# A trunk layer with hierarchical experts: copies, scatters, slots and row loads reworked, and regrouping transfers asked for by ScalarE

**Trace summary.** The page is one execution under the profiler, slowest core; times in us unless marked ns, Lnnn a source line. Parts: engine busy times, 40 slices in busy tenths (PEclk is TensorE's granted clock), DMA queues, the critical chain, the costliest instruction groups (busy, mean ns, idle before and its releaser), DMA issues.

```text
span 912.5 us, 13135 instructions; the slowest of 8 cores (889.4 to 912.5 us)
## 1 busy us (share of the span) xinstructions
PE 622.8 (68%) x3969; PEld 327.9 (36%) x3969; DVE 479.0 (52%) x952; ACT 302.9 (33%) x422; POOL 188.7 (21%) x271
## 2 busy tenths in 40 slices
PE   0527779968888498982881300589894899399890
PEld 0214443534435154451430300355441454144340
DVE  2527666855687256771676430143231233258998
ACT  1501253332515125140311300233231222369883
POOL 2205302300073000700026133000000000316423
PEclk9877989978898669986795555599986899699996
DMA  8792795799058860589505937586797972835733
GB/s 170 116 180 62 193 302 136 124 157 235 14 105 104 171 148 7 104 107 188 128 36 103 221 103 122 128 248 207 190 277 172 258 282 120 312 130 170 261 125 138
DMA packets 49681, 144.95 MB, mean 159 GB/s; under 512 B 14958, under 2 KB 17534, under 8 KB 48774
## 3 DMA queue, kind: packets, MB, share of 16 engines
q1 hardware_dynamic: 40342, 95.26, 33.6%
q0 software_dynamic: 9264, 48.78, 32.7%
HBM read 137.98 MB, written 58.96 MB: 216 GB/s over the span
## 4 chain that ended last, share of the span: by engine, by line
PE 30%; DMA 29%; DVE 17%; issue 9%; POOL 5%; ACT 4%; SPq 4%; DVEq 1%; ACTq 0%; POOLq 0%
DMA arena<-arena 11%; PE pb L1139 6%; DMA arena<-xs 6%; PE pb L1160 5%; PE pb L350 5%; DMA arena<-xslot_spill 5%; DMA arena<-cw_spill 4%; PE pb L1529 3%; PE pb L394 2%; SPq L993 2%; PE pb L373 2%; POOL cw_spill L925 2%; POOL cw_spill L921 2%; DVE arena L1620 1%; PE pb L1115 1%
## 5 line engine op out<-in xcount | busy, mean ns | idle before, releaser
L350 PE MATMUL pb<-arena 128*128 128x512 bf16 x640 | 164.6, 417 | 18.4 <-DVE arena L674 3.8
L350 PEld LDWEIGHTS pb<-arena 128*128 128x128 bf16 x640 | 65.2, 105 | 105.8 <-issue 49.9
L1139 PE MATMUL pb<-arena 128*128 128x416 bf16 x512 | 96.2, 348 | 0.0
L373 PE MATMUL pb<-arena 128*128 128x128 bf16 x576 | 50.5, 242 | 54.8 <-DMA arena<-arena 33.9
L1226 DVE TENSOR_TENSOR arena<-pb,arena 128x416 f32<-128x416 f32 x32 | 18.9, 591 | 103.2 <-DMA arena<-cw_spill 49.6
L1160 PE MATMUL pb<-arena 128*128 128x512 bf16 (+1 forms) x256 | 65.7, 413 | 6.8 <-DVE arena L1204 6.8
L1139 PEld LDWEIGHTS pb<-arena 128*128 128x128 bf16 x512 | 50.8, 100 | 44.0 <-issue 5.8
L394 PE MATMUL pb<-arena 128*128 128x512 bf16 x256 | 62.2, 386 | 4.5 <-issue 2.4
L1529 PE MATMUL pb<-arena 128*128 128x512 bf16 x256 | 61.8, 385 | 0.0
L373 PEld LDWEIGHTS pb<-arena 128*128 128x128 bf16 x576 | 38.5, 109 | 62.2 <-issue 57.7
L510 ACT ACTIVATE arena<-pb,pps 128x512 f32<-128x512 f32 x32 | 22.0, 687 | 82.9 <-PE pb L350 56.7
(11 more groups left out here) (237 smaller groups left out, 1096.8 us busy)
## 6 DMA issues: line engine op xcount, KB each, us to landing
we_spill<-w_e POOLq DMA_DIRECT2D x12, 1536.0 KB, 20.5
arena<-we_spill SPq DMA_DIRECT2D x36, 512.0 KB, 12.6
arena<-xs SPq DMA_DIRECT2D x32, 512.0 KB, 14.8
y_spill<-arena SPq DMA_DIRECT2D x24, 512.0 KB, 8.8
x_spill<-arena SPq DMA_DIRECT2D x16, 512.0 KB, 25.6
arena<-x_spill SPq DMA_DIRECT2D x16, 512.0 KB, 6.0
out<-arena SPq DMA_DIRECT2D x16, 512.0 KB, 2.9
xslot_spill<-arena SPq DMA_DIRECT2D x1, 6144.0 KB, 29.3
```

The lines of the kernel that those rows point to most:

```text
L350: i_ = pe.matmul(b[:, :], slab[sl][:, dc, k * 128:(k + 1) * 128], xnT[:, dc, :], start=dc == 0, stop=dc == 7)
L373: pe.matmul(o, G[:, blk, j:j + 128], Tm[:, blk, j, :], start=j == 0, stop=False)
L1139: i_ = pe.matmul(banks[k][:, 0:WN], wgu[:, n % 5, u, dc, fc * 128:(fc + 1) * 128], xT[:, gi % 2, dc, cols], start=dc == 0, stop=dc == 7)
```

**Timings so far.**

| what | before |
|---|---|
| device time, median of 3 runs | 916.49 us (911.21 to 927.63) |
| profiled execution, its own time | 914.03 us |
| its span on the slowest core | 912.5 us |
| busy PE, DVE, ACT, POOL | 622.8, 479.0, 302.9, 188.7 us |
| queue of SyncE's transfers (q1) | 95.26 MB |
| queue of GpSimd's transfers (q0) | 48.78 MB |

**Reference program.**

```python
def hybrid_mixer(x, w_in, b_in, conf_dw_w, conf_dw_b, conf_ln_g, conf_ln_b, sc_w, sc_b, w_out, b_out):
    h = x @ w_in + b_in
    ...
    a = a_val * jax.nn.sigmoid(a_gate)
    a = causal_depthwise_conv(a, conf_dw_w, conf_dw_b)
    a = jax.nn.silu(layer_norm(a, conf_ln_g, conf_ln_b))
    s = b_gate * causal_depthwise_conv(c_gate * v, sc_w, sc_b)
    return jnp.concatenate([a, s], axis=-1) @ w_out + b_out

def hierarchical_moe(x, w_rg, b_rg, w_re, b_re, w_gate, w_up, w_down):
    ...
    g_p, g_idx = lax.top_k(g_probs, 1)
    ...
    e_p, e_idx = lax.top_k(jax.nn.softmax(e_logits, axis=-1), TOP_K_IN_GROUP)
    ...
    hidden = jax.nn.silu(hg) * hu * combine[:, :, None]
    y = jnp.einsum("nef,efd->nd", hidden, w_down)
    return y.reshape(bsz, t, d)

def reference(x, p, ...):
    x = layer_norm(x, ln_in_g, ln_in_b)
    for i in range(DEPTH):
        mix = hybrid_mixer(...)
        x = layer_norm(ALPHA * x + mix, ln1_g[i], ln1_b[i])
        r = ALPHA * x + hierarchical_moe(...)
        gate = jax.nn.sigmoid(r @ w_pg[i] + b_pg[i])
        x = layer_norm(r + gate * (p[i] @ w_pp[i]), ln2_g[i], ln2_b[i])
    return x
```

**Modification.**

- Experts 2 and 3 in order are copied to bfloat16 too; each copy is asked for in three parts over the slots, every expert with a semaphore of its own.
- ScalarE issues the regrouping transfers of g, in slots 1 to 4 in place of 0 to 3. SyncE no longer has them.
- The statistics, the shifts and the casts of the next tile's rows come two slots later, as do its row loads.
- The routing weights are computed after the ranks and, for the last tile, after the destinations; scatters of a tile are spread over four slots.
- The expert stage asks for its first rows before it waits for the scatters of the weights, for experts 3 and 4 after that, and for `pt` after the second expert.

```diff
--- before.py
+++ after.py
@@ -33,7 +33,7 @@
 CAP = 128
 NSLOT = 24 * 128 + NOV
 ARENA = 205216
-COPIED = tuple(range(4, 16))
+COPIED = tuple(range(2, 16))
 C_PW, C_T1, C_T2, CT_N = 0, 4, 76, 148
 
 PP_BIN = 0
@@ -132,7 +132,7 @@
         s = {}
         names = "pe act dve pool f_pe f_act f_dve f_pool f_ld ld_xh ld_wo ld_pps ld_con ld_row ld_tab ld_dw st_flag " \
                 "st_zero ld_ovx ld_wpg ld_wpp ld_g2 st_acc ld_pt".split()
-        for stem, n in (("cp", 4), ("ld_w", 8), ("ld_xs", 4), ("ld_r", 4), ("st_x1", 4), ("rg", 2), ("sc_x", 4), ("sc_a", 4),
+        for stem, n in (("cp", 16), ("ld_w", 8), ("ld_xs", 4), ("ld_r", 4), ("st_x1", 4), ("rg", 2), ("sc_x", 4), ("sc_a", 4),
                         ("sc_b", 4), ("ld_gu", 5), ("ld_wd", 8), ("lc_gu", 5), ("lc_wd", 8), ("ld_cb", 3), ("ld_xr", 4), ("st_y", 4), ("ld_x1r", 3),
                         ("ld_yr", 10), ("st_out", 3)):
             names += ["%s%d" % (stem, i) for i in range(n)]
@@ -582,8 +582,18 @@
                         hicast(tt - 1, sl - 2)
                     if cur:
                         side(tt, sl)
-                    if cur and tt < 3 and 1 <= sl <= 4:
-                        xcast(tt + 1, sl - 1)
+                    if cur and 1 <= sl < 5:
+                        i = sl - 1
+                        a.wait_ge(s["dve"], at("dve", ("gb", tt, i)))
+                        if tt:
+                            a.wait_ge(s["dve"], at("dve", ("gh", tt)))
+                        m0 = 8 if tt else 0
+                        for bb in range(4):
+                            a.dma_start(out=G[:, 4 * i + bb, m0:136],
+                                         in_=gb[32 * bb:32 * bb + 32, i % 2, :, m0:136]).then_inc(
+                                s["rg%d" % (i % 2)], up("rg%d" % (i % 2), (tt, i), 16))
+                    if cur and tt < 3 and 3 <= sl <= 6:
+                        xcast(tt + 1, sl - 3)
                     if prv and sl == 3:
                         split(tt - 1, 0)
                     if prv and sl == 4:
@@ -764,6 +774,9 @@
                 done(v.tensor_scalar(ovf[:], rk[:], CAP - 0.5, None, ALU.is_gt, ALU.bypass))
                 done(v.tensor_copy(ovb[:], ovf[:]), ("ovb", tt))
                 done(v.tensor_tensor(b1_[:], b1_[:], c3(rk), ALU.add))
+
+            def choose_w(tt):
+
                 v.wait_ge(s["act"], at("act", ("tg", tt)))
                 done(v.tensor_scalar(eqg[:], dg[:], -1.0, 1.0, ALU.mult, ALU.add))
                 done(v.reciprocal(eqg[:], eqg[:]))
@@ -785,7 +798,7 @@
                 done(v.tensor_tensor(cmb[:], cmb[:], eq2[:], ALU.add))
                 done(v.tensor_tensor(comb[:, tt * 4:tt * 4 + 4, :].rearrange("p j (g e) -> p j g e", g=4),
                                      ohg[:].unsqueeze(3).to_broadcast([128, 4, 4, 4]),
-                                     cmb[:].unsqueeze(2).to_broadcast([128, 4, 4, 4]), ALU.mult))
+                                     cmb[:].unsqueeze(2).to_broadcast([128, 4, 4, 4]), ALU.mult), ("cwv", tt))
 
             def choose_c(tt):
 
@@ -812,10 +825,10 @@
             v.bn_stats(sth[0:32, 0, :], xth[:, 0:512])
             done(v.bn_stats(sth[0:32, 1, :], xth[:, 512:1024]))
             v.bn_aggr(mv_in[0:32, 16, :], sth[0:32, :, :]).then_inc(s["dve"], up("dve", "mvh"))
+            v.wait_ge(s["ld_pps"], at("ld_pps", 0))
+            v.tensor_copy(idb[:], idf[:]).then_inc(s["dve"], up("dve", "idb"))
             for j in range(4):
                 xstat(0, j)
-            v.wait_ge(s["ld_pps"], at("ld_pps", 0))
-            v.tensor_copy(idb[:], idf[:]).then_inc(s["dve"], up("dve", "idb"))
             v.memset(neg2[:], -1.0)
             v.memset(br2[:], 0.0)
             v.memset(ones_b[:], 1.0)
@@ -845,8 +858,8 @@
                             taps(sl)
                     if prv and sl < 4:
                         resid(tt - 1, sl)
-                    if cur and sl < 4 and tt < 3:
-                        xstat(tt + 1, sl)
+                    if cur and 2 <= sl <= 5 and tt < 3:
+                        xstat(tt + 1, sl - 2)
                     if tt == 0 and sl == 7:
                         v.wait_ge(s["ld_tab"], at("ld_tab", 0))
                         v.wait_ge(s["ld_con"], at("ld_con", 0))
@@ -874,7 +887,9 @@
                         short(tt, sl - 4)
                     if prv and sl == 7:
                         choose_b(tt - 1)
-            choose_c(3)
+                        if tt == 4:
+                            choose_c(3)
+                        choose_w(tt - 1)
             done(v.tensor_copy(fsb[:], fsum[:]), "fsum")
             v.wait_ge(s["pe"], at("pe", "flag"))
             done(v.tensor_reduce(ftot[:], b_rk[:, 136:140], AX.X, ALU.add))
@@ -918,6 +933,7 @@
                 if tt:
                     q.wait_ge(s["sc_a%d" % j], at("sc_a%d" % j, tt - 1))
                     q.wait_ge(s["sc_b%d" % j], at("sc_b%d" % j, tt - 1))
+                q.wait_ge(s["dve"], at("dve", ("cwv", tt)))
                 q.indirect_dma_start(out=cw_dram[:, :],
                                      out_offset=bass.IndirectOffsetOnAxis(ap=dst_i[:, g, 1:2], axis=0),
                                      in_=cwv[:, g, 0:1], in_offset=None).then_inc(
@@ -942,22 +958,20 @@
             for tt in range(5):
                 cur, prv = tt < 4, tt >= 1
                 for sl in range(8):
+                    weights_in(q, tt, sl)
                     if prv and sl < 4:
                         g = (tt - 1) * 4 + sl
                         q.wait_ge(s["dve"], at("dve", ("mv1", g)))
                         power(("rs1", g), mv1[:, g, 1:2], rs1[:, g:g + 1])
-                    if cur and tt < 3 and sl < 4:
-                        rsx(tt + 1, sl)
+                    if cur and tt < 3 and 2 <= sl <= 5:
+                        rsx(tt + 1, sl - 2)
                     if cur and sl == 6:
                         q.wait_ge(s["dve"], at("dve", ("mvy", tt)))
                         power(("rsy", tt), mvy[:, :, 1], rsy[:], 4)
                         shift(("nby", tt), mvy[:, :, 0], rsy[:], nby[:], 4)
-                    if tt >= 2 and sl == 0:
-                        for j in range(4):
-                            scatter(tt - 2, j)
-                        for j in range(4):
-                            scatter_w(tt - 2, j)
-                    weights_in(q, tt, sl)
+                    if tt >= 2 and sl < 4:
+                        scatter(tt - 2, sl)
+                        scatter_w(tt - 2, sl)
             for j in range(4):
                 scatter(3, j)
             for j in range(4):
@@ -983,16 +997,6 @@
             for tt in range(5):
                 cur, prv = tt < 4, tt >= 1
                 for sl in range(8):
-                    if cur and sl < 4:
-                        i = sl
-                        sp.wait_ge(s["dve"], at("dve", ("gb", tt, i)))
-                        if tt:
-                            sp.wait_ge(s["dve"], at("dve", ("gh", tt)))
-                        m0 = 8 if tt else 0
-                        for bb in range(4):
-                            sp.dma_start(out=G[:, 4 * i + bb, m0:136],
-                                         in_=gb[32 * bb:32 * bb + 32, i % 2, :, m0:136]).then_inc(
-                                s["rg%d" % (i % 2)], up("rg%d" % (i % 2), (tt, i), 16))
                     if tt == 0 and sl < 4:
                         if sl == 0:
                             for j in range(4):
@@ -1021,7 +1025,7 @@
                             s["st_zero"], up("st_zero", 0, 16))
                         sp.dma_start(out=xs_dram[3072:3104, :], in_=zero_b[0:32, :]).then_inc(
                             s["st_zero"], up("st_zero", 0, 16))
-                    if tt < 2 and sl == 5:
+                    if tt < 2 and sl == 7:
                         for j in range(4):
                             sp.wait_ge(s["act"], at("act", ("xcb", tt + 1, j)))
                             xs_load(tt + 2, j)
@@ -1034,12 +1038,10 @@
                                 sp.wait_ge(s["dve"], at("dve", "rows2"))
                             sp.dma_start(out=R[:, j, :], in_=rows_of(xs, tt * 4 + j, HALO)).then_inc(
                                 s["ld_r%d" % j], up("ld_r%d" % j, tt, 16))
-            for n in range(5):
+            for n in range(3):
                 if n in COPIED:
                     load_gu(sp, n)
                     load_wd(sp, n)
-            sp.wait_ge(s["dve"], at("dve", "fint"))
-            sp.dma_start(out=flags_dram[0:1, 0:1], in_=fint[0:1, 0:1]).then_inc(s["st_flag"], up("st_flag", 0, 16))
 
 
         X0, XR0, HID0, CB0, SG20, UT0, YO0, ACC0, WPG0, WPP0, GB20, PT0 = (
@@ -1258,7 +1260,7 @@
             eng.wait_ge(s["pe"], at("pe", ("gu", n - 5, 3) if n >= 5 else ("p", 3, 7, 2)))
             src = (w_e if n not in COPIED else we_dram)[ORD[n]]
             if n in COPIED:
-                eng.wait_ge(s["cp%d" % (n % 4)], at("cp%d" % (n % 4), n))
```

(35 more changed lines are left out.)

**After the run.** New time over old: 1.131, so slower.

| kernel | device time, median | against the kernel before |
|---|---|---|
| before, same chip | 915.64 us (911.21 to 927.63) | 1 |
| with the change | 1035.2 us (1030.93 to 1044.23) | 1.131, 95% interval 1.123 to 1.139 |

The change made the kernel slower by 13%. In some executions of any of these kernels one die runs at a lower granted clock and takes some per cent longer, so ratios are taken from the other executions alone, and where only one or two of those exist the ratio has no interval. The kernel before took 918.9 to 923.6 us (medians) on the chips of the experiments, so ratios are compared, not times.

What follows compares the result with a forecast made beforehand. The prediction took the first stage to be held up less by arithmetic than by waits, with TensorE busy 68% of the span. Gains of 25 + 20 + 18 less 15 made 48 us, from 916.5 to about 868 us (845 to 896).

Steps and rivals of the forecast that it cites:

- cut into thirds: Expert weight copies beside the regrouping of g on ScalarE's own queue; counted within the 20 us gain taken for that regrouping.
- the 15 us given back: Loss set against the gains: later issue, issue time on ScalarE, two more experts copied, later stages limited by transfers.
- The start of tile 0: Load, statistics and next slot follow one another; statistics two slots later and SyncE free gain 25 of 36 us.
- The regrouping of g: Queued on SyncE behind x1 stores and row loads, TensorE waiting 33.9 us; ScalarE's own queue gains 20 us.
- The strongest way to the other side: Regrouping pieces land too late in all sixteen slots, stalling VectorE and ScalarE: about 930 us; chance of slower 0.04.
- The hand-over: To the experts: first row load waits for weight scatters, another runs beside expert loads; easing both, moving weight arithmetic gains 18 us.
- the three gains of the sum: Start of tile 0, 25 us; regrouping of g, 20 us; hand-over to the experts, 18 us.

**Why the prediction was wrong.**

It said 868 us (845 to 896) and faster with a chance of 0.88; measured were 1035.2 us, a ratio of 1.131.

**The main cause.** The change takes the columns of each copied third in two pieces with the piece as outermost dimension, `"p (a b) -> a p b", a=2`. Such a copy of 512 KB runs on 2 of 16 transfer engines and takes 26 us, and GpSimd was held at a later copy until it had landed. GpSimd stood 306.3 us in all before copies, with the small scalings and the row scatters behind them that VectorE and ScalarE need. With nothing changed but sixteen pieces in place of two, the kernel took 887.2 us, 0.967 of before; with no pieces, the thirds as plain rows, 882.9 us, 0.956. With thirds in two pieces alone in the kernel before it took 986.5 us, 1.068.

**What the prediction made of it.** It read the copies as "cut into thirds", a help to the short transfers beside them. Its sum has no term for their shape: the 15 us given back were for later issue, ScalarE's issue time, two more experts and busy transfers in the later stages. That is the step that failed, and in its place tiles 1 to 3 took 138.9 us more. Of this it had a sign in the diff and none in the rows that it read. The Trainium skill, "DMA: Bandwidth & Descriptors", section "Why a DMA increments its semaphore by 16 and not by 1", says that a transfer gets the largest number of engines up to 16 that divides the slowest dimension of both its sides, so 2 here and 16 with sixteen pieces. The trace agrees: with one copy in flight 14.6% of the engines were in use, and the last two of its semaphore's sixteen steps came 21 to 23 us behind the other fourteen; with sixteen pieces it was 78.8%.

**The start of tile 0, 25 us expected: nothing came, because another part of the change took it.** Tile 1 began at 133.0 us where it had begun at 132.2. With the regrouping put back on SyncE in its old slots and all else as in the change, it began at 118.6 us: 13.6 of the 25 us were there. Two things stood against them. The row load of 21.0 us was the last of two waits that end together, at 70.0 us, for the first regrouping landed at 69.0 (from the records of its semaphore); so the start has its first wait without the row load too. And on ScalarE's queue that regrouping, asked for at the same time (46.0 us), landed at 76.9. On the eight cores of each kernel it landed 25.3 to 31.2 us after its last request in the six kernels that issue it from ScalarE, and 18.6 to 23.1 us in the three that issue it from SyncE. The transfer engines are full then (share 1.02 from 30 to 60 us before the change); why the one queue comes off worse is open.

**The regrouping of g, 20 us expected: it cost instead.** Its own queue is no gain: issued by ScalarE in its old slot, in the kernel before, it gave 908 and 914 us beside 919. One slot later, in that kernel, it gave 998.8 us (1.081), and TensorE waited 133.3 us for it, with 41.2 us the longest. Beside whole copies the transfers land late whichever queue they are in. The chain of the kernel before has them on SyncE's queue, in tiles 1 to 3:

```profile
176.33 27.75 DMA arena<-arena
281.81 35.55 DMA arena<-arena
389.49 41.18 DMA arena<-arena
```

One slot later on ScalarE's queue the late ones took 37.8, 50.5 and 45.4 us. A slot is some 11 us, but TensorE's wait in tiles 1 to 3 grew by more, from 5.2, 12.2 and 16.4 us to 30.6, 41.2 and 34.6: it now falls on the third convolution of a tile in place of the fourth, with more of the tile's work behind it. In the changed kernel the regrouping as changed costs 0.03 (1.131 against 1.101 with SyncE in the old slots), about 27 us, half of it in tile 0. The strongest way to the other side, as the prediction had it, was late regrouping and 930 us: it is real, but in the change it is the smaller part. That an engine's own queue is no gain is also what the Trainium skill says in the same page, section "Issuing engines are not separate DMA queues": transfers of all engines run on the same sixteen. The trace agrees as to the time (0.99).

**The hand-over, 18 us expected: 20 us came.** From the router's last product to the first large matrix product of the experts it took 67.0 us (517.1 to 584.1) and then 46.9 us (656.8 to 703.8). VectorE's weight arithmetic, now behind the destinations, gives 4.2 us of it. The rest comes behind the last row scatter: the first rows are asked for at 681 us, while the weight scatters are being issued. The later rows still stand behind the scatters' landing, at 692 us. On the eight cores the part behind the last row scatter took 38.4 to 51.5 us before and 26.4 to 31.8 us with the change. This term was right in size and, as far as the traces show, in cause.

**The bookkeeping.** On the slowest core of each kernel: tile 0 longer by 0.8 us, tiles 1 to 3 up to the router's last product longer by 138.9 us, the hand-over shorter by 20.1, the experts shorter by 3.2, the last stage longer by 0.4: 116.8 us, the growth of the span. Plain thirds with all the rest came to 0.956, near the 0.947 of the forecast, and that is luck in part: of the three gains of the sum only the hand-over was in that kernel (46.6 us against 67.0). There the start of tile 0 gave nothing, and TensorE waited 66.6 us for the regrouping, where it had been 33.9. Its tiles 1 to 3 were some 13 us shorter than before all the same; no run says why.

**What stays open.** That the narrow form of the copies makes the loss is shown, and that as many packets spread over sixteen engines don't make it. Whether two engines with few packets would do so was not run. Nor was it tried why GpSimd stands until an earlier copy has drained; it stood 306.3 us where a copy puts about 128 packets on each engine and is slow, 117.6 us where it puts 128 and is fast, and 1.7 us where it puts 8 (128 over sixteen), which looks like a limit on packets waiting per engine. What the regrouping would cost beside plain thirds was not run either.

**What to carry to other kernels.**

Look at the outermost dimension of every transfer that a change rewrites: bytes can be fine while the transfer runs on a few engines. The share of its queue with one transfer in flight tells it in one line. A packet count that grows tenfold for the same bytes is a reason to look and no proof: sixteen pieces had the same count and were fast.

An engine with 21% busy time can set the end of a kernel if it can be stopped: ask what stands behind each transfer in its program. Before counting a wait as gained, find what lands next behind it, and ask which other part of the change moves that. Count a later request for a transfer as lost slack, whatever queue it goes to.

**What the runs showed of the hardware.**

- With an outermost dimension of 2, a copy of 512 KB used 14.6% of sixteen engines for 26.2 us; with 16 it used 78.8% for 7 us. Three narrow copies together used 38.1%, more than two engines could give: they ran side by side, yet GpSimd issued no fourth one for 24.7 us.
- A narrow copy comes with 1792 packets of 4 B, 8.2 ns each, for its 256 packets of data. Most of "under 512 B" in the page then counts no data.
- Copies in pieces of 256 B took more of the engines than plain rows (q0 42.5% of the span against 33.6%), and hardly more time (887.2 against 882.9 us).
- Under full transfer engines the same first regrouping landed 25.3 to 31.2 us after its last request when ScalarE issued it, and 18.6 to 23.1 us when SyncE did.
- A whole expert's copy goes in packets of 32 KB that take 4.1 us each; thirds in rows go in packets of 4 KB and 0.39 us. In the otherwise same kernel the first gave 931.1 us and the second 882.9 us. The runs don't separate the size of the packets from the spreading of the thirds over the slots.
